# Sample attention's page loads in another order, and VectorE's work reordered between the up and the down products of a Strassen MLP

## The edit

In sample attention SyncE asks for the keys of batches 3, 4 and 5 before the new values 2 and 3 and the value pages of batch 3 (whose keys and values were asked for page by page, in pairs), and for the keys of batch 7 before the value pages of batches 4 and 5. Behind the up product VectorE no longer makes the four sums of the last chunk and the low part of step 2 first: it drains piece 0 of step 0, makes that low part, goes on with the drains, and makes the sums in two halves, after step 1 and after piece 0 of step 2. SyncE stores the last chunk's four sums behind the load of step 7 instead of behind that of step 4, and VectorE waits for those stores before the drains of step 3.

```diff
         @block.sync
         def _(sp):
+            load_keys(sp, 3)
+            load_keys(sp, 4)
+            load_keys(sp, 5)
             load_new_v(sp, 2)
             load_new_v(sp, 3)
-            load_pages(sp, 3)
-            load_keys(sp, 4)
-            load_keys(sp, 5)
+            load_values(sp, 3)
             sp.wait_ge(kT_done, 4)
             load_keys(sp, 6)
+            sp.wait_ge(kT_done, 16)
+            load_keys(sp, 7)
             load_new_v(sp, 4)
             load_values(sp, 4)
             load_values(sp, 5)
-            sp.wait_ge(kT_done, 16)
-            load_keys(sp, 7)
             sp.wait_ge(pv_done, 1)
...
-            for n in (3, 4):
+            for n in range(3, ND):
                 sp.wait_ge(db_lo, n - 2)
                 load_raw_b(n)
-            for j, buf in ((T1, T1s), (T2, T2s), (T3, T3s), (T4, T4s)):
-                sp.wait_ge(ts_done, 4 * LASTC + (T1, T2, T3, T4).index(j) + 1)
-                store_h(LASTC, j, buf)
-            for n in range(5, ND):
-                sp.wait_ge(db_lo, n - 2)
-                load_raw_b(n)
+                if n == 7:
+                    for j, buf in ((T1, T1s), (T2, T2s), (T3, T3s), (T4, T4s)):
+                        sp.wait_ge(ts_done, 4 * LASTC + (T1, T2, T3, T4).index(j) + 1)
+                        store_h(LASTC, j, buf)
                 if n == 5:
...
             def sums_h(c):
 
+                first_sums_h(c)
+                last_sums_h(c)
+
+            def first_sums_h(c):
+
                 dve.wait_ge(h12, c + 1)
...
                 v.tensor_tensor(T2s, C22s, T1s, ALU.subtract).then_inc(ts_done, 1)
+
+            def last_sums_h(c):
+
                 v.tensor_tensor(T3s, C22s, C12s, ALU.subtract).then_inc(ts_done, 1)
...
-            sums_h(LASTC)
-            low_d(2)
             for n in range(ND):
+                if n == 3:
+                    for j in (T1, T2, T3, T4):
+                        dve.wait_ge(h_st[j], 16 * NCH)
                 for mt in range(4):
                     drain(n, mt)
+                    if n == 0 and mt == 0:
+                        low_d(2)
                     if mt == 1 and n + 3 < ND:
                         low_d(n + 3)
+                    if n == 1 and mt == 3:
+                        first_sums_h(LASTC)
+                    if n == 2 and mt == 0:
+                        last_sums_h(LASTC)
```

## What the kernel has to compute

```python
PAST_LEN, PAGE_SIZE, D_MODEL, D_FF = 512, 128, 1024, 4096   # 4 pages a batch, 8 batches

def sample_sparse_attention(...):
    # top-k positions by indexer scores, then over the selected rows:
    k_sel = jnp.where(in_past, cache_k[layer, phys, off], k_new[b_ix, nidx])
    v_sel = jnp.where(in_past, cache_v[layer, phys, off], v_new[b_ix, nidx])
    out = attend_selected(q, k_sel, v_sel, idx, q_pos, rel_bias)   # softmax(q k + bias) v

def merge_and_ffn(...):
    x = x + mix @ w_o
    h = rms_norm(x, norm2_g)
    return x + jnp.square(jax.nn.relu(h @ w_up)) @ w_down
```

## The kernel as it stood

| what | value |
|---|---|
| median of three runs | 1775.27 us |
| profiled execution, its own time | 1779.73 us |
| its span | 1777.9 us |
| TensorE matmul busy | 1648.8 us (93%) |
| VectorE busy | 1162.2 us (65%) |
| ScalarE busy | 738.9 us (42%) |
| GpSimd busy | 703.9 us (40%) |
| idle of TensorE before the first matmul of down pieces (L139, `db_hi`) | 13.9 us in all, 8.1 of it for VectorE's L3444 |

### One profiled run, no edit

The page is one execution under the profiler, slowest core; times in us unless marked ns, Lnnn a source line. Parts: engine busy times, 40 slices in busy tenths (PEclk is TensorE's granted clock), DMA queues, the critical chain, the costliest instruction groups (busy, mean ns, idle before and its releaser), DMA issues.

```text
span 1777.9 us, 31464 instructions
## 1 busy us (share of the span) xinstructions
PE 1648.8 (93%) x12368; PEld 1511.8 (85%) x12368; DVE 1162.2 (65%) x1918; ACT 738.9 (42%) x1333; POOL 703.9 (40%) x435
## 2 busy tenths in 40 slices
PE   5999879978999998997799999899999989999998
PEld 5997559968999865555599998899999989999998
DVE  5684666998865538773343158765555578988786
ACT  6423546647433526453322235344444433333342
POOL 6121117785121100000544341354444477777792
PEclk8999989989999998999899999999999989999999
DMA  5322151313953105005553432564444464444422
GB/s 161 101 84 58 40 66 52 93 53 96 164 130 117 34 16 192 1 1 157 167 183 109 134 98 84 167 193 160 161 140 140 156 243 161 167 158 137 142 86 98
DMA packets 170198, 209.11 MB, mean 118 GB/s; under 512 B 27411, under 2 KB 114419, under 8 KB 170003
## 3 DMA queue, kind: packets, MB, share of 16 engines
q1 hardware_dynamic: 170050, 207.10, 38.6%
HBM read 148.28 MB, written 58.78 MB: 116 GB/s over the span
## 4 chain that ended last, share of the span: by engine, by line
PE 30%; POOL 10%; DVE 3%; DMA 3%; issue 2%; ACT 2%; SPq 1%; DVEq 0%; ACTq 0%; POOLq 0%
PE psum L139 10%; PE psum L141 10%; PE psum L140 10%; POOL da_lo L3248 5%; DMA view_at<-hid_dram 3%; POOL view_at L3257 1%; ACT da_hi L3124 1%; POOL view_at L3264 1%; POOL view_at L3267 1%; POOL view_at L3260 1%; SPq L2710 1%; DVE view_at L3328 1%; DVE view_at L3459 0%; PE psum L2849 0%; ACT db_hi L3119 0%
## 5 line engine op out<-in xcount | busy, mean ns | idle before, releaser
L139 PE MATMUL psum<-db_hi,da_hi 128*128 128x264 f32 x896 | 256.7, 286 | 13.9 <-DVE view_at L3444 8.1
L139 PE MATMUL psum<-b_hi,ua_hi 128*128 128x264 f32 x896 | 256.8, 287 | 10.6 <-DVE psum L3392 3.8
L140 PE MATMUL psum<-db_lo,da_hi 128*128 128x264 f32 x896 | 256.5, 286 | 0.0
L141 PE MATMUL psum<-db_hi,da_lo 128*128 128x264 f32 x896 | 256.5, 286 | 0.0
L141 PE MATMUL psum<-b_hi,ua_lo 128*128 128x264 f32 x896 | 255.5, 285 | 0.0
L140 PE MATMUL psum<-b_lo,ua_hi 128*128 128x264 f32 x896 | 255.1, 285 | 0.0
L139 PE MATMUL psum<-h_hi,w_hi 128*128 128x352 f32 x600 | 197.4, 329 | 19.5 <-POOL w_lo L211 19.5
L3244 POOL TENSOR_TENSOR ua_lo<-view_at,ua_hi 128x512 fp32r<-128x512 f32 x99 | 137.4, 1392 | 188.7 <-ACT ua_hi L3053 188.6
L140 PE MATMUL psum<-h_lo,w_hi 128*128 128x352 f32 x600 | 194.5, 324 | 0.0
L141 PE MATMUL psum<-h_hi,w_lo 128*128 128x352 f32 x600 | 194.3, 324 | 0.0
L211 POOL TENSOR_TENSOR w_lo<-view_at,w_hi 128x2048 fp32r<-128x2048 f32 (+1 forms) x18 | 81.1, 4506 | 280.5 <-ACT w_hi L205 280.4
(11 more groups left out here) (396 smaller groups left out, 4060.4 us busy)
## 6 DMA issues: line engine op xcount, KB each, us to landing
hid_dram<-view_at SPq DMA_DIRECT2D x112, 264.0 KB, 2.1
view_at<-hid_dram SPq DMA_DIRECT2D x56, 528.0 KB, 3.8
view_at<-w_in SPq DMA_DIRECT2D x18, 1024.0 KB, 5.6
view_at<-w_up SPq DMA_DIRECT2D x16, 1024.0 KB, 6.4
view_at<-w_down SPq DMA_DIRECT2D x32, 512.0 KB, 5.7
gate_dram<-view_at SPq DMA_DIRECT2D x48, 176.0 KB, 2.0
view_at<-gate_dram SPq DMA_DIRECT2D x16, 528.0 KB, 4.5
view_at<-cache_k SPq DMA_DIRECT2D x32, 256.0 KB, 3.4
```

The source lines that it names most:

```text
L139: nc.tensor.matmul(out, lhs[0], rhs[0], start=start, stop=False, skip_group_check=more)
L140: nc.tensor.matmul(out, lhs[0], rhs[1], start=False, stop=False, skip_group_check=more)
L141: return nc.tensor.matmul(out, lhs[1], rhs[0], start=False, stop=stop, skip_group_check=more)
```

## Measured

The edit cost 0.63% of the run time.

The changed kernel takes 1786.56 us (median of seven runs, 1782.79 to 1790.87), the kernel before 1775.27 us in the same comparison (1772.20 to 1781.92): the ratio is 1.0063 with a 95% interval of 1.0045 to 1.0080, that is 11 us slower (8 to 14). The profiled execution took 1787.3 us, with a span of 1785.5 us.

A forecast was written before the change was run, and what follows sets the result against it. The prediction took TensorE to bound the kernel and counted only its waits: plus 8 to 9 us between up and down products, about zero in sample attention, giving 1783.5 us, between 1774 and 1788.

The forecast's parts named there:

- VectorE's early drain takes away TensorE's wait of 8.12 us, and TensorE is 3 us ahead when step 3 ends.: Between up and down products: first drain at about 1419 us, the wait removed, step 3 ending at about 1447 us.
- The stores land at about 1456 us in the clock of the trace before.: Down step 3: 1.1 MB of stores, queued behind weights and step 7's load, hold its drain some 10 us.
- The passage costs 8 to 9 us, 2.5 of it for the clock.: Between up and down products: TensorE restarts 6.5 us later, at about 1457 us, plus about 2.5 us of clock recovery.
- the 10 forecast: End of down step 3: a new TensorE standstill of about 10 us in place of the old 8.12.
- Nothing later has slack.: After the passage between up and down products: nothing later gives back the 8 to 9 us lost.
- In sample attention the earlier keys and the later gate weights come to zero.: Sample attention: the key wait of 2.58 us goes, split pairs add 2 us to the queue; sum about zero.
- a term that was named and not priced: Sample attention: gate weights land later and ScalarE takes them ahead of the second group's probabilities; no size of its own.

## Looking back

### Why the prediction was right, and where its steps were not

The prediction was 1783.5 us, between 1774 and 1788, and slower; it came to 1786.56 us. The main cause is the one that it named: the last chunk's four sums are now stored behind 2 MB of weights on SyncE's queue, and VectorE may not empty the results of down step 3 (its drains) before they are stored. In the changed kernel VectorE stood 7.68 us for these stores and TensorE 5.90 us at that place. With the MLP part of the change alone, the passage between up and down products (from the last matmul of down step 0 to the first of step 7) took 56.00 us, against 46.27 in the kernel before, and the time was 0.41% above the kernel before (0.26 to 0.57); with the stores put ahead of the weights, and nothing else moved, the passage took 48.49 us and the time was 0.03% above (-0.09 to 0.15).

- *VectorE's early drain takes away TensorE's wait of 8.12 us, and TensorE is 3 us ahead when step 3 ends.* This failed. That wait did go, but near the end of step 3 TensorE had lost some 2 us, not won 3. Waits of 5.14, 1.12, 1.62 and 1.76 us, 9.64 us together, had come in its place before the stores mattered at all. The first comes because the last drains of step 0 now stand behind the low part of a later step's operand, which VectorE makes when ScalarE has made the high part, and ScalarE waits for GpSimd's sums; the others, because the chunk's sums still have to be made, now between the drains of step 2. VectorE's order was changed, its work and GpSimd's chain were not. That is also why the kernel with the stores put first gained nothing on the kernel before.
- *The stores land at about 1456 us in the clock of the trace before.* Right in kind, and 2 us short. The drains of step 3 waited until 1460.77 us in a trace in which step 0 ended 2.9 us later, so at about 1457.9 us; 1 us of this is that GpSimd's fourth weight sum, which lets the weights go, ended 1 us later after step 0. The four stores were issued from 1449.85 to 1452.41 us and landed 8.6 to 8.8 us after issue, where the median store of this kind takes 2.1 us: they queued behind the weights and the load of step 7, which had landed at about 1457.8 us. The Trainium skill says in "DMA: Bandwidth & Descriptors", section "Two DMAs through the same engine are not ordered", that within one queue of a DMA engine descriptors start in order, though an earlier one need not have finished writing when a later one completes; the trace agrees with the first half in so far as the stores, issued last, landed last. Nothing here shows the second half.
- *The passage costs 8 to 9 us, 2.5 of it for the clock.* It cost 10.29 us in the profiled pair: 7.42 us more waiting (15.54 against 8.12) and 2.87 us that the matmuls themselves took longer. About 2 us of this is the clock: TensorE ran at half clock (granted 0.50) for 5.51 us after the wait of 5.14 us and for 4.28 us after that of 5.90, against 5.85 us after the one wait of the kernel before. The new standstill was 5.90 us and not the 10 forecast, since TensorE came to it late and not early.
- *Nothing later has slack.* This failed, to the good. The rest, from step 7 to the end, took 299.79 us instead of 305.40. In the kernel before TensorE runs into GpSimd's weight chain in the middle of the down product: it waits 1.40, 2.40 and 1.11 us at 1584, 1628 and 1671 us, and of these only one of 1.01 us is left after the change. Nearly all of the 5.6 us lies in six of the 56 steps (26, 27, 32, 33, 53 and 54), the first four around the first two of these waits. Of the seven kernels measured, the two that start step 7 5 us or more later than the kernel before, the whole change and its MLP part alone, have the short rest (299.79 and 299.01 us); the others take 303.97 to 305.79 us. That a TensorE that starts later meets a chain that is ready is read from this; no run tested it by itself.
- *In sample attention the earlier keys and the later gate weights come to zero.* This failed, by a term that was named and not priced. The gate weights did land later, ScalarE did take them ahead of the probabilities, and the value products started 1.6 us later than before, relative to the first key transpose. To this came 1 us of value products at a lower clock and 2.54 us in the mixing, which began at a granted clock of 0.50 where before it was 1.00: 5.1 us in all. With the page order alone, on the MLP of before, these two stages took 159.16 us and the time was 0.14% above the kernel before (-0.01 to 0.29); with ScalarE's two copies exchanged they took 152.82 us and the time was 0.09% below (0.23% below to 0.06% above).

So the mechanism of the loss was forecast and measured, but that the number held is in part luck, since errors of both signs met: 2 us short in the passage, 5 us short in sample attention, and 5.6 us that came back later. With both orders put right in the whole change, the stores ahead of the weights and the probabilities ahead of the gate weights, the loss falls from 0.63% to 0.12% (-0.01 to 0.25). These two places in the order of work carry most of the loss; without them the reordering shows no gain that the time can tell.

### What to carry to other kernels

When a wait is removed, look for what the same engine waits for next: here VectorE's drains then stood behind ScalarE's copies, GpSimd's sums and VectorE's own sums, and four smaller waits (9.64 us) took back more than the 8.12 us won, before the new wait for the stores came. A transfer on which an engine will wait has to be asked for ahead of large ones on the same queue that are needed later, and an engine that runs in order should take what is ready before it waits for a late load. And a loss early in a stage that is near the pace of another engine's chain can be partly given back, so that the end moves by less than the place where the time was lost.

### What the runs showed of the hardware that was not expected

- The down product's weight chain comes no faster than TensorE needs it. GpSimd's fourth sum of a double chunk's weights ends at 1570.60 and 1614.40 us in two double chunks of the kernel before, 43.8 us apart, and TensorE at full clock takes 41.1 us for the seven steps of one (1468.0 to 1509.1 us for steps 7 to 13). The spacing is not a fixed one: with the MLP part of the change alone, where TensorE does not run into the chain, it is 40.7 to 41.8 us from the third double chunk to the seventh. Timeline of GpSimd, then of TensorE, ScalarE and VectorE, before the change:

```profile
1567.17 3.43 POOL L3267 TENSOR_TENSOR view_at<-view_at,view_at 128x1024 f32<-128x1024 f32 x1
...
1610.99 3.41 POOL L3267 TENSOR_TENSOR view_at<-view_at,view_at 128x1024 f32<-128x1024 f32 x1
...
1583.99 0.39 PE L139 MATMUL psum<-db_hi,da_hi 128*128 128x264 f32 x1 [1.40 <-DVE view_at L3459]
...
1580.94 1.09 ACT L3119 ACTIVATE db_hi<-view_at 128x1056 fp32r<-128x1056 f32 x1 [9.25 <-DMA view_at<-hid_dram]
...
1582.06 1.26 DVE L3423 TENSOR_TENSOR db_lo<-view_at,db_hi 128x1056 fp32r<-128x1056 f32 x1 [4.31 <-ACT db_hi L3119]
```

  The load of the next double chunk's first block stands behind that chain's weights on SyncE's queue; ScalarE waits 9.25 us for it, VectorE 4.31 us for ScalarE, and TensorE 1.40 us for VectorE's drain.

- Keys that were loaded earlier were worth little, because the queue that brings them with the value pages was no shorter. The page loads left SyncE's queue one after the other, about 1.05 us each where each looks up its page (12 in 12.54 us); with one batch's key and value pages split, which had shared four look-ups, the gate weights left the queue 46.40 us after its first issue instead of 44.75. With ScalarE's copies exchanged as well, TensorE reached the second group's value products 7.7 us earlier, waited 6.74 us for the value pages, and the stage took 60.15 us instead of 61.05.
